# A streaming encoder layer on eight cores: matmuls on x times g, the norm's factor applied after PSUM

### What does this kernel compute?

```python
def _rms(x, g):
    return x * lax.rsqrt(jnp.mean(x * x, axis=-1, keepdims=True) + EPS) * g
...
h = _rms(x, g_mix)
z = h @ w_in                      # 1024 -> 2048 columns, split as [b | c | v | u]
a = b * causal_dwconv3(c * v)     # 3 taps, 512 channels
p = scale * blockdiag_linear(trailing_mean_w(u) - u)      # windows 2, 4, 8, 16
x = x + concat(a, p) @ w_out
f = relu(_rms(x, g_mlp) @ w_up)
x = x + (f * f) @ w_down          # 1024 -> 4096 -> 1024
x = x + (p_i @ w_ple) * sigmoid(_rms(x, g_ple) @ w_ple_gate)
y = _rms(x, g_final)
```

### Which lines change?

The matmuls of the mixer, the MLP and the gate read x * g in bf16, written by ScalarE before the norm is known. The reciprocal of the root multiplies what comes out of PSUM: u by r, v by r squared (c * v then has both factors), the convolution's sum once by r for b, the MLP inside the rectifier's operation, the gate logits ahead of the sigmoid. Evictions of u, v and the rectifier move from ScalarE to VectorE; squares of the rectified values go to ScalarE. The u groups come first; two groups of tile 0 and four of tile 1 are started before their norm's sum and hold their banks until it is there. Loads are reordered, the reciprocal is cut in four, the last norm is pipelined by piece, and part of the final scaling goes to ScalarE and GpSimd. x * g has five buffers shared by tiles.

```diff
-ZORDER = [("v", 0), ("v", 1), ("c", 0), ("c", 1), ("b", 0), ("b", 1), ("u", 0), ("u", 1), ("u", 2), ("u", 3),
+ZORDER = [("u", 0), ("u", 1), ("u", 2), ("u", 3), ("v", 0), ("v", 1), ("c", 0), ("c", 1), ("b", 0), ("b", 1),
...
+        def xg(self):
...
+                pg.op("act", lambda e, k=k: e.activation(out=HBUF[i][:, k, 0:n], in_=xs(t, k, self.full), func=AF.Copy,
+                                                         scale=gcol[:, g, k:k + 1]),
...
+            q = (n + 3) // 4
+            for a in range(0, n, q):
+                pg.op("dve", lambda e, a=a: e.reciprocal(out=rt[:, a:min(a + q, n)], in_=rt[:, a:min(a + q, n)]), 0.06 + 0.0065 * q,
...
+    def zevac(t, kind, c, b, slot, N, C, p0, n, hist):
...
+            pg.op("dve", lambda e: e.tensor_tensor(out=C.U[:, c, 15 - lead:15 + n], in0=PS[b][:, z0 - lead:z0 + n],
+                                                   in1=N.rt[:, z0 - lead:z0 + n], op=ALU.mult),
...
+            pg.op("dve", lambda e: e.scalar_tensor_tensor(out=C.dT[:, c, 0:n], in0=sums, scalar=1.0 / WINDOWS[c],
+                                                          in1=C.U[:, c, 15:15 + n], op0=ALU.mult, op1=ALU.subtract),
...
+            pg.op("dve", lambda e: e.tensor_tensor(out=C.vS[:, slot, 2 - lead:2 + n], in0=PS[b][:, z0 - lead:z0 + n],
+                                                   in1=N.r2[:, z0 - lead:z0 + n], op=ALU.mult),
...
+            pg.op("act", lambda e: e.activation(out=C.acc[:, slot, 0:n], in_=C.hcv[:, c, 0:n], func=AF.Copy, scale=ccol[:, c:c + 1]),
...
+            pg.op(("dve", "pool"), lambda e: e.tensor_tensor(out=C.acc[:, slot, 0:n], in0=C.acc[:, slot, 0:n], in1=N.rt[:, z0:z0 + n],
...
# the MLP
-        pg.op("act", lambda e: e.activation(out=RTMP[rs], in_=PS[b][:, 0:TN], func=AF.Relu), c_act(TN),
+        pg.op("dve", lambda e: e.scalar_tensor_tensor(out=TMP[rs], in0=PS[b][:, 0:TN], scalar=0.0, in1=RM[t], op0=ALU.max, op1=ALU.mult),
+        pg.op("act", lambda e: e.activation(out=FT[w % NFT][:, c, :], in_=TMP[rs], func=AF.Square), c_act(TN),
...
# the gate
+        pg.op("dve", lambda e: e.tensor_tensor(out=TMP[qs], in0=PS[bg][:, 0:TN], in1=N.rt, op=ALU.mult), c_dve(TN),
+        pg.op("act", lambda e: e.activation(out=TMP[qs], in_=TMP[qs], func=AF.Sigmoid), c_act(TN),
...
+    N1[0].xg()
+    N1[0].pre(quarters=True, fast=True)
+    held = zhold(0, 0, 2)
+    N1[0].S()
+    zflush(0, held)
+    zrun(0, 2, 6)
+
+    N1[1].xg()
+    N1[1].pre(fast=True)
+    held = zhold(1, 0, 4)
+    N1[1].S()
+    zrun(0, 6, 13)
+    zflush(1, held)
+    zrun(0, 13, 16)
+    zrun(1, 4, 16)
...
-    NL[4].pre(quarters=True, fast=True)
-    last(4)
+    NL[4].tail()
+    NL[4].y((1, 4, 7))
```

More of the change, by code:

```diff
@@ L131, in schedule, with _pass @@
                 at[n.i] = t
+        for _ in range(3):
+            self._pass(at, t)
+            at = {n.i: self.est[n.i][1] for n in nodes if n.engs == ("pe",)}
+            t = max(at.values())
+    def _pass(self, at, t):
+        nodes = self.nodes
         for n in reversed(nodes):
@@ L264, in c_dve, with c_acts, c_dves @@
     return 0.15 + 0.00105 * n
+def c_acts(n):
+    return 0.20 + 0.00097 * n
+def c_dves(n):
+    return 0.15 + 0.0013 * n
 def c_dve2(n):
@@ L329, in build_program @@
             pg.place(("x", t, k), o + k * W[t] * 4, W[t] * 4)
[L330 to L335, removed]
+    HBUF, H_o = [], []
+    for i in range(3):
+        H_o.append(per.take(KD * TW0 * 2))
     o = per.take(NCST * 4); cst = vf32(o, NCST); pg.place(("cst",), o, NCST * 4)
@@ L345, in build_program @@
         pg.place(("sq", 0, q), o + q * 2 * TW0 * 4, 2 * TW0 * 4)
+    for k in range(KD):
+        pg.place(("sqk", k), o + k * TW0 * 4, TW0 * 4)
     RT = []
-    for i in range(2):
+    for i in range(4):
         o = per.take(TW0 * 4); RT.append(vf32(o, TW0)); pg.place(("rt", i), o, TW0 * 4)
+    RM = []
+    for t in range(NT):
+        o = per.take(TN * 4); RM.append(vf32(o, TN)); pg.place(("rm", t), o, TN * 4)
     wout_o = per.take(16384)
@@ L410, in build_program @@
     wgate = vbf(wout_o, 8192).rearrange("p (k n) -> p k n", k=KD); pg.place(("wgate",), wout_o, 16384)
-    FT, RTMP, SG, PTMP = [], [], [], []
-    NF_SLOTS = 4
-    for w in range(NF_SLOTS):
+    FT, TMP = [], []
+    NFT, NTMP = 4, 6
+    for w in range(NFT):
         o = mix_o + ((w + 2) % 4) * 4 * TN * 2
@@ L417, in build_program, with hs @@
             pg.place(("fT", w, k), o + k * TN * 2, TN * 2)
[L418 to L421, removed]
+    H_o.append(CP.off["U"])
+    H_o.append(CP.off["U"] + KD * TN * 2)
+    for i in range(5):
+        w = TW0 if i < 3 else TN
+        HBUF.append(vbf(H_o[i], KD * w).rearrange("p (k n) -> p k n", k=KD))
+        for k in range(KD):
+            pg.place(("H", i, k), H_o[i] + k * w * 2, w * 2)
+    q = Bump(H_o[4] + KD * TN * 2, ARENA_BYTES)
+    for s in range(NTMP):
+        o = q.take(TN * 4); TMP.append(vf32(o, TN)); pg.place(("tmp", s), o, TN * 4)
     o = q.take(4096); wple = vbf(o, 2048).rearrange("p (k n) -> p k n", k=2); pg.place(("wple",), o, 4096)
+    PT = []
     for s in range(2):
[L424 to L428, removed]
+        o = q.take(2 * TN * 2); PT.append(vbf(o, 2 * TN).rearrange("p (k n) -> p k n", k=2)); pg.place(("pT", s), o, 2 * TN * 2)
+    HA = (0, 1, 0, 1, 0)
+    HB = (2, 1, 0, 3, 4)
     def xs(t, k, full=False):
         return X[t][:, k, :] if full or t else X[0][:, k, NHALO:TW0]
-    def hs(t, k, full=False):
-        return Hw[t][:, k, :] if full or t else Hw[0][:, k, NHALO:TW0]
+    def hs(t, k):
+        return HBUF[HB[t]][:, k, 0:TN]
     rtrot = [0]
@@ L443, in __init__ @@
             self.n = W[t] if self.full else TN
+        def xg(self):
+            t, g, n = self.t, self.g, self.n
+            i = (HA if self.full else HB)[t]
+            for k in range(KD):
+                pg.op("act", lambda e, k=k: e.activation(out=HBUF[i][:, k, 0:n], in_=xs(t, k, self.full), func=AF.Copy,
+                                                         scale=gcol[:, g, k:k + 1]),
+                      c_acts(n), reads=[("x", t, k), ("cst",)], writes=[("H", i, k)])
         def pre(self, quarters=False, fast=False):
@@ L477, in pre, with tail, square @@
                 step *= 2
-        def S(self):
[L481 to L484, removed]
+        def tail(self):
+            t, n, b = self.t, self.n, nextbank()
+            i = rtrot[0] % 4
+            rtrot[0] += 1
+            rt, rk = self.rt, self.rk = RT[i][:, 0:n], ("rt", i)
+            at = lambda k: SQA[:, k * TW0:k * TW0 + n]
+            key = lambda k: ("sq", 0, k // 2)
+            for k in range(KD):
+                def square(e, k=k):
+                    if e is nc.vector:
+                        return e.tensor_tensor(out=at(k), in0=xs(t, k), in1=xs(t, k), op=ALU.mult)
+                    return e.activation(out=at(k), in_=xs(t, k), func=AF.Square)
+                pg.op(("act", "dve"), square, (c_act(n), c_dves(n)), reads=[("x", t, k)], writes=[("sqk", k)])
+                if 1 <= k <= 5:
+                    pg.op("dve", lambda e, k=k: e.tensor_tensor(out=at(0), in0=at(0), in1=at(k), op=ALU.add), c_dves(n),
+                          reads=[("sqk", 0), ("sqk", k)], writes=[("sqk", 0)])
+            for i, k in enumerate((0, 6, 7)):
+                pg.op("pe", lambda e, i=i, k=k: e.matmul(PS[b][:, 0:n], lhsT=ones, rhs=at(k), start=(i == 0), stop=(i == 2)), 4 * c_pe(n),
+                      reads=[("ones",), ("sqk", k)], writes=[("ps", b)])
+            pg.op("act", lambda e: e.activation(out=rt[:, 0:1], in_=epsb[:, 0:1], func=AF.Sqrt), 0.2,
+                  reads=[("tmp", i) for i in range(NTMP)], writes=[rk], table="sqrt")
+            pg.op("act", lambda e: e.activation(out=rt, in_=PS[b][:, 0:n], func=AF.Sqrt, bias=epsb[:, 0:1], scale=1.0 / D),
+                  c_acts(n), reads=[("ps", b), ("epsb",)], writes=[rk], table="sqrt")
+            pg.op("dve", lambda e: e.reciprocal(out=rt, in_=rt), 0.05 + 0.0065 * n, reads=[rk], writes=[rk])
+        def S(self):
+            n, b = self.n, nextbank()
+            if self.g == 1:
+                self.rt, self.rk = RM[self.t], ("rm", self.t)
+            else:
+                i = rtrot[0] % 4
+                rtrot[0] += 1
+                self.rt, self.rk = RT[i][:, 0:n], ("rt", i)
+            rt, rk = self.rt, self.rk
             pg.op("pe", lambda e: e.matmul(PS[b][:, 0:n], lhsT=ones, rhs=SQA[:, 0:n], start=True, stop=True), 4 * c_pe(n),
@@ L492, in h, with y @@
+            if self.full:
+                i = rtrot[0] % 4
+                rtrot[0] += 1
+                r2, r2k = RT[i][:, 0:n], ("rt", i)
+                self.r2, self.r2k = r2, r2k
+                pg.op("act", lambda e: e.activation(out=r2, in_=rt, func=AF.Square), c_act(n), reads=[rk], writes=[r2k])
+        def y(self, shared=()):
             t, g, n = self.t, self.g, self.n
             for k in range(KD):
[L494 to L512, removed]
+                if k in shared:
```

(188 more changed lines are left out.)

171 lines of the change are left out of this document (77 added, 94 removed).

### What does the profiler show before the change?

The page is one execution under the profiler, slowest core; times in us unless marked ns, Lnnn a source line. Parts: engine busy times, 40 slices in busy tenths (PEclk is TensorE's granted clock), DMA queues, the critical chain, the costliest instruction groups (busy, mean ns, idle before and its releaser), DMA issues.

```text
span 829.4 us, 12309 instructions; the slowest of 8 cores (822.8 to 829.4 us)
## 1 busy us (share of the span) xinstructions
PE 752.8 (91%) x3984; PEld 404.8 (49%) x3984; DVE 604.6 (73%) x889; ACT 229.0 (28%) x353; POOL 246.3 (30%) x261
## 2 busy tenths in 40 slices
PE   1759999999999999999999999999999999986780
PEld 0324555555455555555555555555555555543330
DVE  4666869999676965556665556666546899978998
ACT  3213142322232111111111111111222636323650
POOL 2574729483934300000000000000012244435450
PEclk9988888888899999999999999999999999998875
DMA  8894000001186633051230330321400002020014
GB/s 192 173 207 160 1 0 1 1 1 28 24 123 105 107 51 52 2 76 26 44 59 1 52 51 1 59 45 22 79 4 1 2 1 83 1 83 0 1 63 186
DMA packets 9935, 44.95 MB, mean 54 GB/s; under 512 B 1296, under 2 KB 2576, under 8 KB 7312
## 3 DMA queue, kind: packets, MB, share of 16 engines
q0 software_dynamic: 4320, 26.89, 20.8%
q1 hardware_dynamic: 5264, 16.38, 5.7%
q10 hardware_dynamic: 288, 0.88, 0.4%
HBM read 62.45 MB, written 8.59 MB: 86 GB/s over the span
## 4 chain that ended last, share of the span: by engine, by line
PE 86%; DVE 8%; issue 3%; ACT 2%; DMA 1%; DVEq 0%; POOL 0%; SPq 0%; ACTq 0%; POOLq 0%
PE ps L640 26%; PE ps L652 26%; PE ps L535 16%; PE ps L616 8%; PE ps L668 5%; DVE arena L501 4%; PE ps L485 2%; PE ps L665 1%; DVE arena L489 1%; DVE arena L510 1%; DMA arena<-xt 1%; DVE arena L473 1%; PE ps L603 1%; DVE arena L673 0%; ACT arena L671 0%
## 5 line engine op out<-in xcount | busy, mean ns | idle before, releaser
L652 PE MATMUL ps<-arena 128*128 128x416 bf16 x1280 | 232.6, 341 | 4.9 <-DVE arena L645 4.9
L640 PE MATMUL ps<-arena 128*128 128x416 bf16 x1280 | 231.3, 339 | 0.2 <-DVE arena L610 0.2
L610 DVE TENSOR_TENSOR arena<-arena,ps 128x416 f32<-128x416 f32 x320 | 180.0, 582 | 44.8 <-PE ps L616 15.6
L652 PEld LDWEIGHTS ps<-arena 128*128 128x128 bf16 x1280 | 125.6, 98 | 106.9 <-issue 8.5
L640 PEld LDWEIGHTS ps<-arena 128*128 128x128 bf16 x1280 | 125.1, 98 | 100.9 <-issue 1.8
L645 DVE TENSOR_TENSOR arena<-arena 128x416 bf16<-128x416 f32 x132 | 81.4, 617 | 117.8 <-ACT arena L643 117.8
L643 ACT ACTIVATE arena<-ps 128x416 f32<-128x416 f32 x160 | 82.2, 517 | 287.9 <-PE ps L640 287.7
L535 PE MATMUL ps<-arena 128*128 128x416 bf16 (+1 forms) x640 | 143.6, 386 | 15.9 <-DVE arena L501 15.9
L501 DVE SCALAR_TENSOR_TENSOR arena<-arena 128x416 bf16<-128x416 f32 (+1 forms) x117 | 115.6, 1035 | 0.3
L535 PEld LDWEIGHTS ps<-arena 128*128 128x128 bf16 x640 | 69.8, 109 | 85.4 <-issue 25.5
L458 ACT ACTIVATE arena<-arena 128x1664 f32<-128x1664 f32 (+2 forms) x44 | 64.2, 1465 | 144.8 <-DVE arena L610 107.1
(11 more groups left out here) (48 smaller groups left out, 387.0 us busy)
## 6 DMA issues: line engine op xcount, KB each, us to landing
yt<-arena SPq DMA_DIRECT2D x20, 416.0 KB, 2.6
arena<-w_up POOLq DMA_DIRECT2D x8, 1024.0 KB, 10.8
arena<-w_down POOLq DMA_DIRECT2D x8, 1024.0 KB, 11.1
arena<-xt SPq DMA_DIRECT2D x8, 832.0 KB, 20.6
arena<-w_in POOLq DMA_DIRECT2D x8, 512.0 KB, 9.8
arena<-w_out POOLq DMA_DIRECT2D x2, 1024.0 KB, 17.0
arena<-w_gate POOLq DMA_DIRECT2D x1, 2048.0 KB, 16.9
arena<-ppt POOLq DMA_DIRECT2D x1, 1040.0 KB, 25.6
```

The costliest lines, as they stand in the source:

```text
L610: pg.op("dve", lambda e: e.tensor_tensor(out=xs(t, d), in0=xs(t, d), in1=PS[b][:, 0:TN], op=ALU.add), c_dve(TN), reads=[("ps", b), ("x", t ...
L640: pg.op("pe", [lambda e, k=k: e.matmul(PS[b][:, 0:TN], lhsT=UPB[j % 2][:, k, c * 128:(c + 1) * 128], rhs=hs(t, k), start=(k == 0), stop=(k ...
L652: pg.op("pe", [lambda e, i=i, j=j, w=w, k=k: e.matmul(PS[b][:, 0:TN], lhsT=DNB[j % 2][:, k, d * 128:(d + 1) * 128], rhs=FT[w % NF_SLOTS][: ...
```

### What were the times without the change?

| | |
|---|---|
| median of 3 runs | 830.03 us (828.88 to 831.42) |
| profiled execution | 831.13 us |
| span of its slowest core (core 5) | 829.4 us |
| spans of the eight cores | 822.8 to 829.4 us |
| TensorE matmul busy, share | 752.8 us, 91% |
| VectorE busy, share | 604.6 us, 73% |
| ScalarE, GpSimd busy | 229.0 us, 246.3 us |
| mean granted TensorE clock, core 3, core 5 | 0.965, 0.933 |

### What happened to the run time?

Faster: a run takes 4.9% less time than it did.

The changed kernel took 789.07 us (median of 4 runs, 788.85 to 790.25), against 829.82 us before: 0.951 of it, 95% interval 0.9492 to 0.9528. That is 40.8 us less. The profiled execution took 789.27 us, and its slowest core, again core 5, spanned 787.7 us.

What follows compares the result with a forecast made beforehand. It took TensorE to bound the MLP, norm waits and VectorE (TensorE on core 5) the rest. Start 14, mixer's middle 5, gate stage 4 and end 6 us gave 29 us less: 801 us, range 786 to 816.

Steps and rivals of the forecast that it cites:

- The start: Start of the mixer: matmuls from about 13 us, no gap before tile 1, 8 to 12 groups done earlier: 14 us.
- Loads of w_in as the next limit: Start of the mixer: once matmuls begin at about 13 us, loads of w_in limit it until about 41 us.
- The middle of the mixer: Mixer's middle: up to 5 us a tile on cores at full clock, nothing on a core at 0.81; counted as 5 us.
- The forecast saving of 6 us of VectorE a tile: Mixer tile: VectorE loses 16 operations of 1.0 us and group scalings, gains about 16 of 0.6: some 6 of 43 us less.
- The price of the new evictions: Plain evictions given back to VectorE: each costs what the add-back costs, 582 ns.
- the slower case: Mixer: added VectorE operations take about 1.0 us beside GpSimd, TensorE waits for banks, about 838 us; chance of slower 0.04.
- Gate stage: Gate stage: the 7.0 us of waits for h go, partly paid by eight more gate multiplications: 4 us.
- end: Kernel's end: the tree of sums, the table load and three eighths of the final 4.50 us go: 6 us.

### Why was the prediction right, and which terms were mis-sized?

The prediction said 801 us (786 to 816), faster. It was right, 12 us too cautious. The main cause of the measured 40.8 us is that TensorE no longer stands behind the norm at the start of the mixer: with the wait of x times g for the norm put back for tiles 0 and 1 alone, engines, operations and loads as changed, the kernel took 811.74 us in place of 789.07, and 812.16 with the matmuls in nearly the old order. The second cause is that h is off VectorE: with x times g written by VectorE, without any wait, it took 802.92 us. The two costs, 22.7 and 13.9 us, are of two edits made one at a time and need not add up to the gain.

Point by point:

- **The start, forecast 14 us.** The reasoning was that matmuls begin at about 13 us and that the gap before tile 1 closes. The first matmul came at 14.3 us (19.9 before), and tile 2's first w_in group 14.9 us earlier between two cores near full clock, 18.7 us on the slowest core. The wait put back cost more, 22.7 us, because it meets the new order of loads and the new schedule: the first matmul then comes at 32.0 us, 12.1 us later than in the kernel before. Of these, 6.6 us come ahead of the norm's sum, since x of tile 0 lands later, and 5.5 us lie between the sum and the first matmul, where among other things work of tile 1's norm now stands.
- **Loads of w_in as the next limit, until about 41 us.** This step failed. After its first matmul TensorE waits for no load up to 41 us, only for x times g, 3.6 us in all; what holds tile 1 back to 30.7 us is x of tile 1, whose load the chain of the trace shows from 14.6 to 28.2 us. With the loads in their old order, only the pooling weights moved forward, tile 1's first matmul came 3.7 us later and the time was 790.12 us: no measurable cost. The trace after shows VectorE as the next limit instead: from 56 to 100 us it is busy for 41.1 of 44 us on core 5, and TensorE's waits there, 4.5 us, are for evictions.
- **The middle of the mixer, forecast 5 us.** The prediction allowed up to 5 us a tile on the cores at full clock, but nothing on a core at a granted clock of 0.81, which might stay the slowest. This was the worst term: 10 to 13 us were measured, and the step that failed is the core at 0.81. Before, core 3 was held by VectorE (41.2 us for a tile) and core 5 by its clock (43.5 us). After, all eight cores showed a granted clock of 1.00 from 140 to 180 us, so the slowest core too went to what TensorE needs. The low clock also belonged to one execution: in twelve others of the kernel before, of 826.6 to 831.0 us, no core had a mean granted clock under 0.956, against 0.933 on core 5 in the profiled one (831.13 us). The time before did not hang on the core at 0.81; the gain of the cores at full clock, 13 us over three tiles between core 3 before and core 4 after, was the one to forecast.

```profile
141.04:182.19 41.15, 36.43 (x201) 19.62 (x200) 40.46 (x53) 13.05 (x18) 27.06 (x29) 1.00 0.00 1
```

This is one tile of the mixer on core 3 before (length, then busy time of TensorE, weight loads, VectorE, ScalarE, GpSimd; clock): VectorE busy for 40.5 of 41.2 us. A tile after takes 36.9 us on core 4, TensorE busy for 36.0 and VectorE for 34.5. The forecast saving of 6 us of VectorE a tile was met, partly by luck: the terms that it named (16 operations of 1.0 us and four scalings, 1.06 us each in the trace, gone; about 16 of 0.6 us new) add up to over 10 us. The traces have 19.6 us of h and scalings gone, 4.4 us of evictions of u and v and 3.4 us of the pooling's subtraction (GpSimd's before) new, and most of the rest in copies, additions, the convolution and the reciprocal, which each grew by 0.7 to 1.9 us.
- **The price of the new evictions, forecast 0.6 us each, 1.0 in the slower case.** It held: 585 ns for the unchanged add-back and 590 ns for the rectifier on the page, 564 to 582 ns for the mixer's evictions. h had taken 1,035 ns although the same operation with an fp32 result took 635 ns (mean of the last eleven) at the end of the kernel before, where GpSimd is idle. The forecast's slower case, 838 us, needed the evictions to be stretched like h, and they were not.

The Trainium skill ("SBUF — State Buffer", section "SBUF: two separate sides") states that VectorE and GpSimd share a pair of ports, which a VectorE operation with two SBUF inputs competes for, and which is held for a whole instruction. The traces agree in direction: operations with two SBUF inputs took 635 ns with GpSimd idle, 764 in the mean of the scalings that partly ran beside it and 1,035 in the mean of h; evictions with one input from PSUM stayed at 585. No run here took GpSimd away alone.

The Trainium skill ("VectorE: DVE Perf Modes", section "The TRN2 errata") gives (N+151)/0.96 ns for an fp32 tensor_tensor add, held at 512 and 2,048 elements; an estimate from it for 416 elements is 591 ns. The trace's add-back, which takes one of its inputs from PSUM, agrees with 585.

- **Gate stage 4 us, end 6 us.** Together 13 us were measured for these 10 (4.2 us up to the last down-projection and 8.8 behind it), but the split was wrong, and that the sum came near is luck. The new end is worth nothing: with the old end put back the kernel took 787.68 us, the same within the interval. The step that failed counted 6 us for the tree of sums, the table load and three of eight last scalings off VectorE, and left out GpSimd's share, which slowed the remaining scalings from 620 to 764 ns, and the stores behind them: counted from the last down-projection VectorE ended 2.7 us sooner, but the stores, bunched, ran on for 6.5 us in place of 2.9. From the last down-projection to the end, before, then after, core 5:

```profile
731.08:829.40 98.32, 62.57 (x294) 31.34 (x294) 85.78 (x106) 35.40 (x44) 32.88 (x25) 0.78 0.18 70
```

```profile
698.22:787.70 89.48, 57.91 (x299) 30.46 (x297) 76.36 (x113) 47.50 (x65) 49.03 (x41) 0.86 0.22 80
```

VectorE's work fell from 85.8 to 76.4 us, by 9.4, and the stretch by 8.8, but the stretch does not simply go by VectorE's work. With the old end it took 88.6 us with 80.1 us of VectorE, and with x times g written by VectorE, without a wait:

```profile
710.67:801.40 90.73, 58.28 (x299) 30.47 (x297) 79.74 (x121) 43.22 (x57) 52.91 (x43) 0.86 0.22 78
```

Both stay near 89.5 us. What they share with the changed kernel is that no matmul of the gate waits for h, which was one wait of 5.7 us of TensorE there before. That this made the gain is argued; no run put the wait back in the gate stage, and the 4.2 us ahead of it are not traced to a cause.

### What carries over to other kernels?

Where a per-token norm stands ahead of a matmul, feed the matmul with the unnormalized operand and apply the factor where the result leaves PSUM: what counts most is the start of a pipeline, where no other tile can fill the wait. Before counting an operation moved to another engine as a gain, ask which engine bounds that stretch, whether the helper slows it, and what comes behind it, as the stores did here. When two limits lie within a few per cent, such as a low clock on one core and a full VectorE on another, forecast the case in which both go, and look whether other executions show the low clock at all.

### What was not expected of the hardware?

The granted clock: in the profiled execution before, core 5 was at 0.81 (between the two levels of 1.2 and 2.4 GHz) from about 54 to 222 us with TensorE busy almost throughout, after an idle gap of 9.0 us; core 3 had the same gap and showed 0.96 to 1.00 from 100 us to 182. After, without that gap, all cores showed 1.00 from 140 to 180 us. The gap alone does not bring the low clock: with the wait for the norm put back at tiles 0 and 1, TensorE stood 9.4 us at the same place, up to 54.4 us, and all eight cores showed 1.00 in that window. With x times g on VectorE and TensorE waiting up to 3.4 us at a time, the same window showed 0.87 on core 3. Why core 5 stayed low and core 3 did not is left open; no run here isolates it.
